# Five expert weight blocks are copied ahead as bf16 instead of ten

### What is the reference?

```python
def reference(x, ...):
    h = x
    # mixer: projections, short convolution, gated delta rule in both directions, pooling branch
    h = h + _hybrid_mixer(_rmsnorm(h, norm_mix_w[0]), w_in[0], conv_w[0], ...)
    # 16 experts, each takes its 256 best tokens
    h = h + _expert_choice_ffn(_rmsnorm(h, norm_ffn_w[0]), router_w[0],
                               expert_w_gate[0], expert_w_up[0], expert_w_down[0])
    return _rmsnorm(h, norm_final_w)

def _expert_choice_ffn(xn, router_w, w_gate, w_up, w_down):      # D = 1024, F = 2048, E = 16
    cap = EC_CAPACITY * T // N_EXPERTS                           # 256
    probs = softmax(xn @ router_w)
    gate, idx = lax.top_k(jnp.swapaxes(probs, 1, 2), cap)
    xg = xn[bidx, idx]
    h = silu(einsum('becd,edf->becf', xg, w_gate)) * einsum('becd,edf->becf', xg, w_up)
    y = einsum('becf,efd->becd', h, w_down) * gate[..., None]
    return jnp.zeros_like(xn).at[bidx, idx].add(y)
```

### What was edited?

Only two lists change. The copies of the delta rule are gone, the units that are copied ahead are others, and the buffers in DRAM shrink to five units. The remaining five copies stand where the first five stood.

```diff
-PRE = [3, 6, 9, 12, 15, 18, 20, 23, 25, 28]
+PRE = [4, 9, 14, 19, 24]
 
-PRE_AT = [("x", 0), ("p", 3), ("p", 7), ("p", 8), ("z", 0)] + [("d", t) for t in (3, 5, 8, 10, 13)]
+PRE_AT = [("x", 0), ("p", 3), ("p", 7), ("p", 8), ("z", 0)]
 assert len(PRE_AT) == len(PRE)
```

### What did one profiled run look like?

One profiled execution on the slowest core, in us unless ns is written; L12 is line 12 of the kernel. 1 busy time (PEld: TensorE's weight loads), 2 busy tenths in 40 slices (PEclk: granted clock), 3 DMA queues, 4 the chain that ended last, 5 costly groups with the idle time before them and its releaser, 6 DMA issues.

```text
span 2239.5 us, 40612 instructions; the slowest of 8 cores (2195.8 to 2239.5 us)
## 1 busy us (share of the span) xinstructions
PE 1551.6 (69%) x15377; PEld 1120.2 (50%) x15377; DVE 866.3 (39%) x1839; ACT 644.9 (29%) x1291; POOL 463.8 (21%) x440
## 2 busy tenths in 40 slices
PE   1666876977878886884498757565856757758662
PEld 1322435867667675553376545444644545545441
DVE  2699663756565666435422202110211202111014
ACT  4567652433433433331121101010111101111004
POOL 1244013343244352111011101110111101111000
PEclk9988898989998997976699988787978988788886
DMA  8999999077576565998579999999999999999998
GB/s 195 116 104 116 106 107 100 3 81 91 60 88 77 67 72 84 241 247 155 100 192 161 226 167 219 178 216 176 214 189 206 223 170 220 226 167 223 171 168 322
DMA packets 134925, 349.38 MB, mean 156 GB/s; under 512 B 6736, under 2 KB 13776, under 8 KB 132176
## 3 DMA queue, kind: packets, MB, share of 16 engines
q0 software_dynamic: 117600, 297.97, 82.7%
q1 hardware_dynamic: 17136, 48.81, 6.6%
HBM read 517.85 MB, written 100.66 MB: 276 GB/s over the span
## 4 chain that ended last, share of the span: by engine, by line
PE 50%; another core or an unknown queue 15%; DVE 9%; issue 8%; DMA 8%; ACT 6%; SPq 2%; POOL 1%; DVEq 0%; ACTq 0%; POOLq 0%
PE ps L757 17%; PE ps L737 9%; PE ps L586 6%; DMA h_rows<-arena,idx 4%; DVE arena L1116 3%; PE ps L592 3%; PE ps L368 2%; PE ps L547 2%; DMA h_rows<-arena 1%; DMA xn_rows<-arena 1%; PE ps L422 1%; PE ps L659 1%; DMA arena<-h_rows 1%; PE ps L724 1%
## 5 line engine op out<-in xcount | busy, mean ns | idle before, releaser
L757 PE MATMUL ps<-arena 128*128 128x256 bf16 x4096 | 546.3, 293 | 295.8 <-DVE arena L1412 175.9
L757 PEld LDWEIGHTS ps<-arena 128*128 128x128 bf16 x4096 | 424.3, 105 | 419.9 <-issue 316.3
L1412 DVE TENSOR_TENSOR arena<-arena,ps 128x256 bf16<-128x256 f32 x256 | 107.4, 420 | 638.6 <-ACT arena L1036 638.6
L737 PE MATMUL ps<-arena 128*128 128x512 bf16 x1024 | 272.6, 395 | 33.4 <-DMA arena<-wd 29.3
L1036 ACT ACTIVATE arena<-ps 128x256 f32<-128x256 f32 x256 | 96.6, 385 | 601.8 <-PE ps L757 601.8
L586 PE MATMUL ps<-arena 64*64 64x128 f32 (+1 forms) x2560 | 165.2, 270 | 24.7 <-issue 18.8
L368 PE MATMUL ps<-arena 128*128 128x512 bf16 x512 | 138.1, 430 | 58.3 <-ACT arena L811 34.5
L737 PEld LDWEIGHTS ps<-arena 128*128 128x128 bf16 x1024 | 103.5, 102 | 117.8 <-issue 47.9
L586 PEld LDWEIGHTS ps<-arena 64*64 64x64 f32 x2560 | 134.3, 146 | 40.9 <-issue 36.8
L1116 DVE SCALAR_TENSOR_TENSOR arena<-arena,cw 128x2048 f32<-128x2048 f32 x48 | 135.9, 2831 | 9.4 <-ACT arena L813 4.8
L1431 DVE TENSOR_SCALAR arena<-ps,gate 128x512 f32<-128x512 f32 x32 | 22.5, 746 | 283.3 <-DMA h_rows<-arena,idx 281.6
(11 more groups left out here) (247 smaller groups left out, 2270.6 us busy)
## 6 DMA issues: line engine op xcount, KB each, us to landing
arena<-wg POOLq DMA_DIRECT2D x22, 2048.0 KB, 60.0
arena<-wu POOLq DMA_DIRECT2D x22, 2048.0 KB, 72.1
arena<-wd POOLq DMA_DIRECT2D x22, 2048.0 KB, 78.8
arena<-pre_gu POOLq DMA_DIRECT2D x10, 4096.0 KB, 77.2
pre_gu<-wg POOLq DMA_DIRECT2D x10, 2048.0 KB, 25.0
pre_gu<-wu POOLq DMA_DIRECT2D x10, 2048.0 KB, 43.6
pre_dn<-wd POOLq DMA_DIRECT2D x10, 2048.0 KB, 61.3
arena<-pre_dn POOLq DMA_DIRECT2D x10, 2048.0 KB, 70.4
```

Source lines behind the costliest of these rows:

```text
L737: op = e.matmul(pf(jc * 2 + half), HTT[:, fc, jc * 128:(jc + 1) * 128], WDN[u % 3][:, fc % 8, half * 512:(half + 1) * 512], start=(fc == 0 ...
L757: op = e.matmul(pf(hb)[:, gu * 256:(gu + 1) * 256], WGU[u % 3][:, gu, dc, (fc % 8) * 128:(fc % 8 + 1) * 128], XG[e_ % 2][:, dc, :], start= ...
L1412: e.tensor_tensor(out=HTT[:, fc, :], in0=SGs[fc % 2][:, :], in1=pf(4 + fc % 2)[:, 256:512], op=ALU.mult).then_inc(S["e_ht"], 1)
```

### How fast was the old version?

| | before |
|---|---|
| time, median of 3 (lowest to highest) | 2245.46 us (2240.73 to 2246.82) |
| the profiled execution's own time | 2241.32 us |
| its span, slowest core (all cores) | 2239.5 us (2195.8 to 2239.5) |
| TensorE (PE) busy | 1551.6 us, 69% |
| VectorE (DVE) / ScalarE (ACT) / GpSimd (POOL) busy | 866.3 / 644.9 / 463.8 us |
| moved by this core's DMA | 349.38 MB, mean 156 GB/s |
| HBM read / written | 517.85 / 100.66 MB |

### What was predicted before the run?

The prediction took full DMA engines to bound the expert stage, with TensorE waiting for weights, and the copies to slow the delta rule though nothing waits for them. 93 - 77 = 16 us longer gave 2261 us, range 2232 to 2292 us.

### Did it help?

The edit cost 0.88% of the run time.

| | before | after |
|---|---|---|
| time, median of 4 | 2245.15 us | 2265.33 us (2257.36 to 2269.0) |
| ratio | | 1.0088, 95% interval 1.0055 to 1.0122 |
| span of the slowest core | 2239.5 us | 2255.6 us |
| moved by this core's DMA | 349.38 MB | 317.92 MB |

What follows compares the result with a forecast made beforehand.

Steps and rivals of the forecast that it cites:

- the experts pay: Expert stage: five more units loaded as float32, 5 x 18.5 us, about 93 us longer, all on the path setting the end.
- the delta rule gives most of it back: Delta rule: without the copies beside it the matmuls run faster; 77 us counted as coming back.
- the bound: Delta rule: 6988 matmuls at 450 in 25 us take about 388 us, not some 480; at most 90 us back.
- the sum: Whole kernel: 93 - 77 = 16 us longer, 2261 us; chance of slower by over 0.3% 0.67.
- The way to the other side: Delta rule recovers 90 us, experts lose only 75 us behind TensorE's work: 2230 us; faster by over 0.3% had chance 0.19.

### Why was the prediction right?

The kernel streams the experts' weights in 32 units, each 6 MB as bf16 and 12 MB as float32. The change drops five copies that converted a unit from float32 to bf16 ahead of time, beside the delta rule, and so five more units are loaded as float32 in the expert stage.

**Right: the experts pay, and the whole price is on the path.** The forecast was 5 x 18.5 = 93 us, from a DMA that lands 164 GB/s while it converts and 320 GB/s while it loads bf16. The trace shows 99 us (median of the cores; 110 on the slowest). With the five loads put back to bf16 and nothing else, the kernel took 2167 us in place of 2265; with all ten copies still made and only the five loads made float32, 2332 us in place of 2245. The price of a unit is thus 17 to 20 us by the timed runs (87/5 and 99/5). By the trace the term was 6 us too small. An estimate says where these 6 us lie: five units are 31.5 MB more to read, and at the 320 GB/s at which bf16 is read that takes 98 us; the forecast's 164 GB/s for a converting load amounts to reading at 328 GB/s, and a window of the kernel after shows 159 GB/s.

**Right: the delta rule gives most of it back.** The forecast took 77 us, with 90 us as the bound, from 452 matmuls in 25 us without DMA and 263 in the worst window with it. The stage ended 82 us sooner as the median of the cores, and 96 us sooner on the slowest. The forecast went below its bound with the caution that full clock might not hold and that the later steps carry other work; this was not needed: from 400 to 783 us the clock was 1.00, with 446 matmuls in 25 us on average. The bound of 90 us counted every matmul at the quiet pace, and the slowest core passed it slightly.

**Right by luck in part: the sum.** Both terms were low, by 6 and 5 us on the median core and by 17 and 19 us on the slowest, and the two errors cancelled: 16 us were forecast, 20 were measured, 2261 against 2265 us. By the timed runs each term has two values, 87 and 99 us for the loads and 79 and 67 us for the copies, and the forecast of 93 and 77 lies within both. The way to the other side that was named, a full gain in the delta rule and only 75 us lost in the experts, failed in its second half: the DMA stays full for nearly the whole expert stage, and the loads cost their full price, 99 us, so none of it hid behind TensorE.

**Not seen: why a copy slows a stage that never waits for it.** The forecast took the loss from the windows and named no mechanism. The runs show it. TensorE's instructions arrive by DMA in blocks of 16 KB, 256 instructions each. While a copy of 6 MB keeps the DMA engines full these blocks come late: on the slowest core TensorE stood still for 61 us with nothing to wait for that the profile shows, in pieces of 2.0 us on average and 4.0 us at most. All 142 such stalls over 1 us of the eight cores, from 380 to 780 us, ended within 1.7 us after a block had landed, and at those landings TensorE had always used up the instructions it had (the same count at 107 of the 108 that could be counted). 103 of the 142 stalls were met by a stretch at a granted clock of 0.50; the 4 us after a stall of 4.0 us were all at 0.50. Idle time is 52 of the 96 us of the slowest core, slower matmuls the other 44. Issuing as many tiny DMAs from GpSimd cost nothing (2268 against 2265 us). Moving the bytes in pieces of 0.5 MB cost nothing either where they did not pile up: on one core 2222 matmuls in 120 us at a DMA share of 0.62, as with no DMA, against 1708 with whole copies at 0.66. Where the pieces did pile up, at a DMA share of 1.00, they cost as well: 860 matmuls in 65 us against 1204.

**The main cause of the measured outcome** is therefore one exchange: five float32 units cost the DMA-bound experts 99 us, and the end of the copies returns 82 us to the delta rule, on the median core. Each term stands alone in a run that has only that one: +87 us (ratio 1.0387) and -79 us (ratio 0.965). Their sum is 8 us against the 20 measured; the 12 us between are within the intervals of the ratios, each about 13 us wide to either side, so that the runs neither show nor rule out that the two terms add to each other a little.

Left open: why the converting DMA lands half the bytes of a plain one. A float32 unit is read at 2 x 164 GB/s and a bf16 one at 320 GB/s, so the rate of bytes read is about the same, but no run tells a limit of the core's DMA engines from one of the memory that the eight cores share. What makes the instruction block late was not tried either: its packet takes 1.1 us with a copy and without, so the delay lies before it starts, but no run tells a run of queued packets from engines that are merely full.

### What carries over to other kernels?

Background DMA has a price even where nothing waits for it: compare TensorE's pace in windows with and without it, and look for "issue" idle time in pieces of some microseconds. A prefetch in small DMAs that are spaced so that the engines are never full for long may be nearly free where the same bytes at once are not; small pieces that pile up cost as well. Here three of the five copies in pieces made the kernel before 1% faster in the one run of it. Before work is taken out of a stage, price what it saved in the stage that is bound by DMA: 17 to 20 us a unit there against 13 to 16 us a copy here, by the timed runs, was a small loss.

### What did the hardware show that was not expected?

- While a copy of 6 MB keeps the DMA engines full, the 16 KB instruction blocks come so late (9.7 us apart in a full stretch, where the kernel after uses one up every 6.8 us) that TensorE runs out of instructions and idles up to 4 us at a time (61 us in all on the slowest core), and the granted clock falls from 1.00 to 0.50 after 103 of 142 such stalls.
- The cores drift apart under such stalls: the delta rule ended over a range of 38 us among the cores with the copies, and of 7 us without.
- A copy of 0.5 MB every 6 us or so, DMA share 0.62, left matmuls and clock untouched; the same pieces piled up, DMA share 1.00, did not.
